# A two-layer hybrid trunk in three token groups instead of two, with mixers and pools set between the pieces of another group's FFN

**Trace summary.** One profiled execution on the slowest core, in us unless ns is written; L12 is line 12 of the kernel. 1 busy time (PEld: TensorE's weight loads), 2 busy tenths in 40 slices (PEclk: granted clock), 3 DMA queues, 4 the chain that ended last, 5 costly groups with the idle time before them and its releaser, 6 DMA issues.

```text
span 2414.3 us, 42425 instructions; the slowest of 8 cores (2411.5 to 2414.3 us)
## 1 busy us (share of the span) xinstructions
PE 2324.4 (96%) x15519; PEld 1478.1 (61%) x15536; DVE 899.7 (37%) x1810; ACT 628.2 (26%) x1448; POOL 291.0 (12%) x513
## 2 busy tenths in 40 slices
PE   6999999999999997999999999989999999979998
PEld 3555655666666665666656665556666666656665
DVE  3222587522242226222432238762223322362224
ACT  4111154311121114212231114432111211151111
POOL 1001143000100000001000013400000001030000
PEclk9999999999999998999999999999999999989999
DMA  7538432444444442434564534354443544334442
GB/s 166 82 60 139 62 44 42 72 78 75 75 70 80 72 78 45 97 67 77 106 150 68 91 58 72 55 71 71 70 70 54 97 68 72 54 62 80 68 73 75
DMA packets 68408, 184.96 MB, mean 77 GB/s; under 512 B 9616, under 2 KB 18256, under 8 KB 67920
## 3 DMA queue, kind: packets, MB, share of 16 engines
q0 software_dynamic: 53568, 157.34, 40.5%
q1 hardware_dynamic: 14640, 24.90, 3.5%
HBM read 329.58 MB, written 11.99 MB: 141 GB/s over the span
## 4 chain that ended last, share of the span: by engine, by line
PE 85%; DVE 8%; issue 3%; ACT 2%; DMA 1%; DVEq 0%; ACTq 0%; SPq 0%; POOL 0%; POOLq 0%
PE ps_gupair L311 68%; PE ps_bk L311 17%; DVE sb_hT L708 2%; DVE sb_st L807 1%; DVE sb_rp L775 1%; DMA sb_wring<-wgu 1%; DVE sb_xs L882 1%; DMA sb_xs<-xin 0%; DVE sb_reg L833 0%; DVE sb_xs L716 0%; DVEq L281 0%; DVE sb_ovl L757 0%; DVE sb_xs L682 0%; ACT sb_sqr L533 0%; DVE sb_rp L771 0%
## 5 line engine op out<-in xcount | busy, mean ns | idle before, releaser
L311 PE MATMUL ps_gupair<-sb_hT,sb_wring 128*128 128x384 bf16 (+4 forms) x8688 | 1338.9, 317 | 8.7 <-DVE sb_hT L708 4.8
L311 PEld LDWEIGHTS ps_gupair<-sb_hT,sb_wring 128*128 128x128 bf16 x8688 | 852.6, 98 | 490.3 <-issue 21.8
L675 DVE TENSOR_TENSOR sb_ovl<-sb_rp,ps_gupair 128x384 bf16<-128x384 f32 (+4 forms) x528 | 279.2, 529 | 971.6 <-PE ps_gupair L311 967.2
L526 ACT ACTIVATE sb_rp<-ps_gupair 128x384 f32<-128x384 f32 (+4 forms) x528 | 248.2, 470 | 994.3 <-PE ps_gupair L311 994.0
L311 PE MATMUL ps_bk<-sb_ovl,sb_wring 128*128 128x384 bf16 (+4 forms) x2312 | 374.5, 315 | 2.0 <-DVE sb_xs L876 2.0
L311 PE MATMUL ps_gupair<-sb_ovl,sb_wring 128*128 128x384 bf16 (+4 forms) x2312 | 374.4, 315 | 1.1 <-DVE sb_xs L876 0.5
L311 PEld LDWEIGHTS ps_bk<-sb_ovl,sb_wring 128*128 128x128 bf16 x2312 | 226.1, 98 | 127.5 <-issue 3.2
L311 PEld LDWEIGHTS ps_gupair<-sb_ovl,sb_wring 128*128 128x128 bf16 x2312 | 226.1, 98 | 126.3 <-issue 1.7
L910 POOL DMA_DIRECT2D sb_wring<-wgu x176 | 93.6, 533 | 1208.8 <-PE ps_gupair L311 1068.3
L545 ACT ACTIVATE sb_rp<-sb_xs 128x384 f32<-128x384 f32 (+4 forms) x168 | 84.2, 501 | 430.5 <-DVE sb_xs L682 430.3
L708 DVE SCALAR_TENSOR_TENSOR sb_hT<-sb_xs,sb_cst,ps_bk 128x384 bf16<-128x384 f32 (+4 forms) x280 | 148.7, 584 | 28.7 <-ACT ps_bk L555 28.5
(11 more groups left out here) (122 smaller groups left out, 824.3 us busy)
## 6 DMA issues: line engine op xcount, KB each, us to landing
sb_wring<-wgu POOLq DMA_DIRECT2D x176, 512.0 KB, 5.9
sb_wring<-wd POOLq DMA_DIRECT2D x128, 352.0 KB, 5.4
sb_wring<-wmi POOLq DMA_DIRECT2D x46, 256.0 KB, 5.6
sb_wring<-wmo POOLq DMA_DIRECT2D x16, 256.0 KB, 4.5
sb_xs<-xin SPq DMA_DIRECT2D x4, 768.0 KB, 17.7
y_main<-sb_xs SPq DMA_DIRECT2D x8, 384.0 KB, 2.5
sb_xs<-xin SPq DMA_DIRECT2D x4, 400.0 KB, 7.7
sb_xs<-xin SPq DMA_DIRECT2D x1, 1536.0 KB, 6.3
```

The costliest lines, as they stand in the source:

```text
L311: return self.e.matmul(out, lhsT=lhsT, rhs=rhs, start=start, stop=stop)
L526: self.e.activation(out=M.rp[:, sl.i, 0:n], in_=M.bank[ug.i][:, 0:n], func=AF.Silu).then_inc(S.silu.h, S.silu.tick((g.i, f, j, s.idx)))
L675: self.e.tensor_tensor(out=M.aT[:, j, s.c0:s.c1], in0=M.rp[:, sl.i, 0:n], in1=M.bank[uu.i][:, 0:n], op=ALU.mult).then_inc(S.a.h, S.a.tick( ...
```

**Old kernel.**

| what | value |
|---|---|
| time, median of 3 runs | 2417.15 us (lowest 2416.19 us) |
| the profiled execution: its time, and the span of its slowest core | 2415.87 us, 2414.3 us |
| TensorE busy | 2324.4 us, 96% of the span |
| VectorE, ScalarE, GpSimd busy | 899.7, 628.2, 291.0 us |
| mean granted TensorE clock of the eight cores | 0.989 to 0.990 |
| chain that ended last | TensorE 85%, VectorE 8%, issue 3%, ScalarE 2%, DMA 1% |

**Reference program.**

```python
def rmsnorm(x, g):
    y = x * lax.rsqrt(jnp.mean(x * x, axis=-1, keepdims=True) + RMS_EPS)
    return y * g
def swiglu(x, w_gate, w_up, w_down):            # 1024 -> 2816 -> 1024
    return (jax.nn.silu(x @ w_gate) * (x @ w_up)) @ w_down
...
for layer in range(2):
    x = x + 0.5 * swiglu(rmsnorm(x, g[0]), ...)
    h = rmsnorm(x, g[1])
    if layer == 0:
        q, k, v, gate_b, gate_c, hc = jnp.split(h @ mix_w_in, SPLITS, axis=-1)
        q, k = rope(q, pos), rope(k, pos)       # x1*cos - x2*sin, x2*cos + x1*sin
        att = window_attention(q, k, v, sink)   # 8 query heads, 2 key heads of 64
        conv = causal_dwconv(gate_c * hc, conv_w)
        mix = concat([att, gate_b * conv]) @ mix_w_out
    else:
        mix = pool_mixer(h, pool_w) * pool_scale   # trailing means over 2, 4, 8, 16 rows
    x = x + mix
    x = x + 0.5 * swiglu(rmsnorm(x, g[2]), ...)
return rmsnorm(x, final_gain)
```

**Patch.** There are three groups of 784, 704 and 768 tokens, of two pieces each; the pieces keep the sizes that they had. Activations and norm outputs have two buffers, so that two groups are in work: while one is in an FFN, a generator yields the steps of the other's mixer, pool or first norm, and a few of them are put after every gate, up, or half of a down row, at a rate that spreads them over 100 such places. The ring shrinks to 11264 columns. Silu is formed from a tanh: ScalarE makes tanh(x/2), VectorE (tanh + 1) * gate and then the product with up, and the factor 0.25 instead of 0.5 follows at the residual. Queries and keys are projected once, with the halves of several heads gathered in one tile; VectorE forms the rotated halves and DMAs of SyncE move them to their heads' partitions. All norms add their squares on VectorE and need one matmul of ones per piece. The last group's pool has no other group beside it.

```diff
-TG = 1168
+TG = 784
+TB = 704
 SW = 400
 TCORE = 2256
-RB = 17024
+RB = 11264
 NWK = 24
-NSQ = 8
+TICKS = 100
...
-    Grp(0, 0, 1168, 128, 144, 1168, None, (0, 400, 784, 1168), (0, 1, 2)),
-    Grp(1, 1168, 1088, 0, 0, 1024, (1024, 1088), (0, 384, 768, 1088), (3, 0, 1)),
+    Grp(0, 0, 784, 128, 144, 784, None, 400, 0, 0),
+    Grp(1, 784, 704, 0, 0, 640, (640, 704), 384, 1, 640),
+    Grp(2, 1488, 768, 0, 0, 768, None, 384, 0, 1280),
...
+        self.xs = [sb("xs0", (KC, TG), F32), sb("xs1", (KC, TB), F32)]
+        self.hT = [sb("hT0", (KC, 16 + TG), BF16), sb("hT1", (KC, 16 + TB), BF16)]
+        self.aT = sb("aT", (NJ, TG), BF16)
         self.wr = sb("wring", (RB,), BF16)
...
     def evac(self, g, f, j, s, ug, uu, sl):
+
         M, S, n = self.M, self.S, s.n
         self.wait_rel(sl)
         self.wait_ge(S.gate, (g.i, f, j, s.idx))
-        self.e.activation(out=M.rp[:, sl.i, 0:n], in_=M.bank[ug.i][:, 0:n], func=AF.Silu).then_inc(S.silu.h, S.silu.tick((g.i, f, j, s.idx)))
-
-    def square(self, nm, s, k, sl, n):
-        M, S = self.M, self.S
-        self.wait_x(nm.g, nm.ni, s, k)
-        if n >= NSQ:
-            self.wait_ge(S.sums, n - NSQ)
-        self.e.activation(out=M.sqr[:, sl, 0:s.n], in_=M.X(s, k), func=AF.Square).then_inc(S.sq.h, S.sq.tick(("slot", n)))
-
-    def square_first(self, nm, s):
-        M, S, g = self.M, self.S, nm.g
-        self.wait_x(g, nm.ni, s, 0)
-        self.e.activation(out=M.rp[:, s.idx, 0:s.n], in_=M.X(s, 0), func=AF.Square).then_inc(S.sq.h, S.sq.tick((g.i, nm.ni, s.idx, 0)))
-
-    def square_add(self, nm, s, k, sl, n, before):
+        self.e.activation(out=M.rp[:, sl.i, 0:n], in_=M.bank[ug.i][:, 0:n], func=AF.Tanh, scale=0.5).then_inc(S.tanh.h, S.tanh.tick((g.i, f, j, s.idx)))
...
     def evac(self, g, f, j, s, ug, uu, sl):
+
         M, S, n = self.M, self.S, s.n
-        self.wait_ge(S.silu, (g.i, f, j, s.idx))
-        self.wait_ge(S.up, (g.i, f, j, s.idx))
-        if g.i == 1 and f == 1:
-            self.wait_ge(S.cvo, "out")
-        if f == 3:
-            self.wait_ge(S.z, (g.i, 2, KC - 1))
-        self.e.tensor_tensor(out=M.aT[:, j, s.c0:s.c1], in0=M.rp[:, sl.i, 0:n], in1=M.bank[uu.i][:, 0:n], op=ALU.mult).then_inc(
-            S.a.h, S.a.tick((g.i, f, j, s.idx)))
+        t, key = M.rp[:, sl.i, 0:n], (g.i, f, j, s.idx)
+        self.wait_ge(S.tanh, key)
+        self.wait_ge(S.gate, key)
+        self.e.scalar_tensor_tensor(out=t, in0=t, scalar=1.0, in1=M.bank[ug.i][:, 0:n], op0=ALU.add, op1=ALU.mult).then_inc(S.silu.h, S.silu.tick(key))
+        self.wait_ge(S.silu, key)
+        self.wait_ge(S.up, key)
+        self.e.tensor_tensor(out=M.aT[:, j, s.c0:s.c1], in0=t, in1=M.bank[uu.i][:, 0:n], op=ALU.mult).then_inc(S.a.h, S.a.tick(key))
...
+    def square_add(self, nm, s, k, t, sl, n):
+
         M, S, g = self.M, self.S, nm.g
-        c = slice(0, s.n)
-        self.wait_ge(S.sq, (g.i, nm.ni, s.idx, k))
+        key = (g.i, nm.ni, s.idx)
+        acc = M.R(s)
+        self.wait_ge(S.sq, key + (0,))
+        self.wait_ge(S.sq, key + (k,))
         if k > 1:
-            self.wait_ge(S.part, (g.i, nm.ni, s.idx, k - 1))
-        if k < KC - 1:
-            self.e.tensor_tensor(out=M.rp[:, s.idx, c], in0=M.rp[:, s.idx, c], in1=M.rp[:, 3, c], op=ALU.add).then_inc(
-                S.part.h, S.part.tick((g.i, nm.ni, s.idx, k)))
-        else:
+            self.wait_ge(S.part, key + (k - 1,))
+        out = acc
+        if k == KC - 1:
             if n >= NSQ:
                 self.wait_ge(S.sums, n - NSQ)
-            self.e.tensor_tensor(out=M.sqr[:, sl, c], in0=M.rp[:, s.idx, c], in1=M.rp[:, 3, c], op=ALU.add).then_inc(
-                S.part.h, S.part.tick(("slot", n)))
-
-    def h(self, nm, s, k, u):
+            out = M.sqr[:, sl, 0:s.n]
+        self.e.tensor_tensor(out=out, in0=acc, in1=M.tq[:, t.i, 0:s.n], op=ALU.add).then_inc(S.part.h, S.part.tick(key + (k,)))
...
+    def rope_a(self, g, t, s, u, r0):
+
         M, S, n = self.M, self.S, s.n
         self.wait_rel(r0)
         self.wait_ge(S.cos, g.i)
-        self.wait_ge(S.prj, (g.i, "a", j, s.idx))
-        self.e.tensor_tensor(out=M.rp[:, r0.i, 0:n], in0=M.bank[u.i][:, 0:n], in1=M.cosT[:, s.c0:s.c1], op=ALU.mult).then_inc(
-            S.rpm.h, S.rpm.tick((g.i, j, s.idx, 0)))
-
-    def rope_sin(self, g, j, s, u, r0, r1):
+        self.wait_ge(S.prj, (g.i, "a", t, s.idx))
+        self.e.tensor_tensor(out=M.mr[:, r0.i, 0:n], in0=M.bank[u.i][:, 0:n], in1=M.cosT[:, s.c0:s.c1], op=ALU.mult).then_inc(
+            S.rpm.h, S.rpm.tick((g.i, t, s.idx, 0)))
+
+    def rope_b(self, g, t, s, ua, ub, r0, r1, st):
+
         M, S, n = self.M, self.S, s.n
-        dst = M.kT[:, 128 + s.c0:128 + s.c1] if j == 8 else M.qT[:, j, s.c0:s.c1]
+        a, b = M.bank[ua.i][:, 0:n], M.bank[ub.i][:, 0:n]
+        x, y = M.mr[:, r0.i, 0:n], M.mr[:, r1.i, 0:n]
+        cos, sin = M.cosT[:, s.c0:s.c1], M.sinT[:, s.c0:s.c1]
+        key = g.i, t, s.idx
         self.wait_rel(r1)
         self.wait_ge(S.sin, g.i)
-        self.wait_ge(S.prj, (g.i, "b", j, s.idx))
-        self.e.tensor_tensor(out=M.rp[:, r1.i, 0:n], in0=M.bank[u.i][:, 0:n], in1=M.sinT[:, s.c0:s.c1], op=ALU.mult).then_inc(
-            S.rpm.h, S.rpm.tick((g.i, j, s.idx, 1)))
-        self.wait_ge(S.rpm, (g.i, j, s.idx, 1))
-        self.e.tensor_tensor(out=dst, in0=M.rp[:, r0.i, 0:n], in1=M.rp[:, r1.i, 0:n], op=ALU.add).then_inc(
-            S.rope.h, S.rope.tick((g.i, j, s.idx)))
-
-    def k_out(self, s, r0, r1):
-        M, S = self.M, self.S
-        c = slice(896 - s.c0, 1088 - s.c0)
-        self.e.tensor_tensor(out=M.kv32[:, :], in0=M.rp[:, r0.i, c], in1=M.rp[:, r1.i, c], op=ALU.add).then_inc(S.rope.h, S.rope.tick("kv32"))
+        self.wait_ge(S.prj, (g.i, "b", t, s.idx))
+        self.e.tensor_tensor(out=y, in0=b, in1=sin, op=ALU.mult).then_inc(S.rpm.h, S.rpm.tick(key + (1,)))
+        self.wait_ge(S.rpm, key + (1,))
+        self.wait_rel(st)
+        self.e.tensor_tensor(out=M.rst[:, st.i, 0, 0:n], in0=x, in1=y, op=ALU.subtract).then_inc(S.rpm.h, S.rpm.tick(key + (2,)))
+        self.wait_ge(S.rpm, key + (2,))
+        self.e.tensor_tensor(out=x, in0=b, in1=cos, op=ALU.mult).then_inc(S.rpm.h, S.rpm.tick(key + (3,)))
+        self.e.tensor_tensor(out=y, in0=a, in1=sin, op=ALU.mult).then_inc(S.rpm.h, S.rpm.tick(key + (4,)))
+        self.wait_ge(S.rpm, key + (4,))
+        self.e.tensor_tensor(out=M.rst[:, st.i, 1, 0:n], in0=x, in1=y, op=ALU.add).then_inc(S.rope.h, S.rope.tick(key))
...
+    def rope_b(self, g, t, s, ua, ub, r0, r1, st):
+
+        M, S, n = self.M, self.S, s.n
+        sem = S.qmv[t, s.idx]
+        for i in range(2):
+            if i == 0:
+                self.wait_ge(S.rpm, (g.i, t, s.idx, 2))
+            else:
+                self.wait_ge(S.rope, (g.i, t, s.idx))
+            for o, h in enumerate(PAIRED[t]):
+                p = 64 * (h // 4) + 32 * i
+                self.e.dma_start(out=M.qT[p:p + 32, h % 4, s.c0:s.c1], in_=M.rst[32 * o:32 * o + 32, st.i, i, 0:n]).then_inc(
+                    sem.h, sem.tick(g.i, 16))
...
+    def step(self):
+        while self.line:
+            if next(self.line[0], self) is not self:
+                return True
+            self.line.popleft()
+        return False
...
+    def beside(self, *gens):
+        self.side.put(*gens)
+        self.block += 1
+        self.steps = 0
+        if self.block < len(self.lengths):
+            self.rate, self.credit = self.lengths[self.block] / TICKS, 0.0
+    def tick(self):
+        self.credit += self.rate
+        if self.urgent.step():
+            return
+        for _ in range(2):
+            if self.credit < 1:
+                return
+            self.credit -= 1
+            if self.side.step():
+                self.steps += 1
+    def drain_side(self):
+        while self.side.step():
+            self.steps += 1
+        if self.block >= len(self.lengths):
+            self.lengths.append(self.steps)
...
+        def step(j, s, w):
+            p = 2 * (self.count("gu") % 2)
+            key = g.i, f, j, s.idx
+            ug, uu = self.bank(p), self.bank(p + 1)
+            sl = self.slot(self.rps, self.count("sg") % 4)
+            U.gate(g, f, j, s, w, ug)
+            self.tick()
+            U.up(g, f, j, s, w, uu)
+            U.evac(g, f, j, s, ug, uu, sl)
+            ug.rel, uu.rel, sl.rel = (S.silu, key), (S.a, key), (S.a, key)
+            self.tick()
         ws = {}
...
+        for s in subs:
             for j in range(JH):
...
+                if s.idx == 0:
                     ws[j] = get(j)
...
+                step(j, s, ws[j])
+                if s.idx == 1:
                     free(ws[j], j)
...
         for j in range(JH, NJ):
             w = get(j)
             for s in subs:
...
+                step(j, s, w)
             free(w, j)
...
+        half = 4
+        for m in range(half):
+            w = getd(m)
+            for s, ns in zip(subs, nxt.subs):
+                row(m, s, ns, w)
```

(240 more changed lines are left out.)

1247 lines of the change are left out of this document (487 added, 760 removed).

**Effect.** Run time went up by 4.9%.

Two executions took 2532.92 and 2534.38 us, against 2415.55 to 2417.15 us before: a ratio of 1.0486, 95% interval [1.0455, 1.0516]. Two more (2672.74 and 2790.56 us), and one of the kernel before (2830.06 us), ran with a die at a lower clock and are left out of every comparison here. The profiled one took 2534.38 us, its slowest core 2532.8 us.

The account below looks back on a forecast made before the run. The prediction took TensorE as the bound: 2415.9 - 41 - 38 - 62 = 2275 us, plus 30 us of new waits, gave 2305 us, range 2255 to 2375 us.

Parts of the forecast that it names:

- 41 and 38 us of TensorE work: On TensorE: 240 matmuls for rotated q and k copies go, 41 us; 118 sums-of-squares matmuls go, 38 us.
- 62 us of pauses: TensorE's pauses in mixers, pools and norms, now with FFN matmuls between their steps: all 62 us counted as gone.
- 30 us of new waits: Allowance for conv tiles in the shorter ring and for chains of softmax and rotated parts: 30 us in all.
- An engine with over half its time free can hide: On VectorE: one more operation per evacuation, 528 x 0.53 = 280 us, would be hidden in its free time.
- The short ring: Conv tiles are held while FFN tiles pass and loading stops: 12 sets allowed 2 us each, a third of a landing.
- The third load of the weights: Three loads of the weights instead of two would raise an FFN's DMA share from 0.49 to about 0.7.
- the 46.3 us before the sums: TensorE's pauses before the sums of squares, 46.3 us, counted among the 62 us that would go.
- The way to the other side: The slower outcome: 2275 + 185 = 2460 us; slower by over 2% was given a chance of 0.06.
- 71 us for a blocking ring: If the ring really blocks: a full 5.9 us landing for each of 12 sets of conv tiles, 71 us.
- 114 us for late engines: If some 570 side steps each stop TensorE 0.2 us because in-order VectorE and ScalarE are late: 114 us.

**Why the prediction was wrong.**

The forecast was 2305 us, from 2415.9 us less 41 and 38 us of TensorE work and 62 us of pauses, plus 30 us of new waits. The kernel took 2534 us. **The main cause: TensorE pauses while the mixers run beside the FFN.** Its pauses in the mixers were 24 us before and are 119 us in the three blocks that hold a mixer now, and the granted clock in these blocks is 0.95, 0.96 and 0.98, where the mixers before had 1.00. At 292.0, 305.4 and 294.8 us of length that is, by estimate, another 33 us of full-speed time. These 95 + 33 = 128 us are more than the whole loss of 117 us. The mixers' length agrees: they take 427 us, where the 339.9 us of before less the 41 us of removed work would have been 299, again 128 us more.

- *The removed work was right.* The sums of squares take 13.6 us instead of 50.9 (37 us, 38 forecast), and 341 matmuls are gone in the trace where 358 were counted off. What the rotated copies alone gave back (41 us by the forecast) wasn't measured.
- *"The other 62 us of pauses are gone" is the step that failed.* The forecast took it that FFN matmuls between the steps of a mixer, pool or norm would cover every wait there; in the mixers the waits grew instead, from 24 to 119 us. An FFN matmul between two steps of a mixer doesn't by itself cover the second's wait. The steps follow each other after as few as 8 FFN matmuls, 1.3 to 1.5 us in the timeline, while the evacuation they need stands in the in-order queues of VectorE and ScalarE with those of the FFN, behind products that themselves wait for TensorE. In one wait followed in the timeline, TensorE lost 2.28 us before the conv's bank came free, with VectorE busy only 53% of that block. The FFN holds four of the eight PSUM banks during gate and up, so that the conv's three projections share one bank and the attention's transposes and products another; before, a mixer could use all eight. That the banks are the root is argued from the code and not tried.
- *The spacing counts, and no one bad place.* Putting the same steps on 75 places of a block instead of 100 took the kernel to 2583 us, 50 us more, and the pauses of the mixer blocks from 119 to 144 us. Two empty steps between the conv's gated product, which frees the conv's bank, and the next projection into that bank removed its 32.8 us wait and gave 25 us, with the pauses still at 96 us. Empty steps behind each rotated piece took 17 us off the waits for rope's banks, other waits grew, and the kernel took 9 us more. With empty steps at both places the mixer blocks took 895.9 us for 892.2. Putting the mixer's steps ahead of the FFN's evacuation gave 29 us and left 101.5 us of pauses. So order explains a part, and many of the waits change places. Whether wider spacing would end them wasn't tried.
- *"An engine with over half its time free can hide" the second VectorE operation:* true of an FFN alone, 0.226 us a token for 0.224 before; not true beside a mixer. Without this operation (and so without a part of the silu, and with the gate's bank free earlier) the kernel took 2486 us, 48 us less, and 94 of the 119 us of pauses stayed. The share of busy time, 53% in the first mixer block, said nothing of how late VectorE answered.
- *The short ring was priced well:* TensorE waited 18.7 us for FFN tiles, where 24 us had been allowed (for conv tiles). The third load of the weights took the DMA share of an FFN from 0.49 to 0.67; about 0.7 was forecast. Not in the sum were 12.4 us before the pool's weights, which no longer go through the ring, and 17.9 us in which VectorE waited for the staging slots of the rotated parts.
- *The clock was missing from the sum.* Its mean fell from 0.989 to 0.974: 0.026 x 2532.8 - 0.011 x 2414.3 = 39 us of full-speed time, an estimate. TensorE was busy 2300.3 us, 55 us more than 2324.4 - 79, and the clock can account for most of that.
- *Two stretches outside the mixers.* The x of the third group is loaded when its buffer's last store has ended; ScalarE stands before the square of it, and the FFN's tanh behind. With that square (and that of the second group) twelve steps later, the block took 161.1 us instead of 180.3. And the last group's pool, counted among the covered, has nothing beside it: in 40 us TensorE paused 22.7 us, at a clock of 0.73. (Of the 46.3 us before the sums that the forecast counted as gone, 12.1 us lay in the first 40 us of the kernel, whose pauses it kept.)
- The way to the other side that the forecast named, 71 us for a blocking ring and 114 us for late engines, gave 2460 us: the ring cost a quarter of its 71 us, and late engines took about 101 of the 119 us in the mixer blocks alone (119.3 less 13.6 us for FFN tiles and 4.2 us for moved queries), near the 114 us. So the mechanism that decided was named and nearly priced, but given a chance of 0.06 and left out of the sum; the half clock, which no term held, came on top.

The pauses as a whole (232.5 us; 58 forecast) and the busy time (55 us over) make up 229 us, the distance from 2305 to 2534. What the mixers would cost with more PSUM banks or over more FFN blocks stays open.

The Trainium skill, in "Perfetto Trace Analysis" under "Optimization Strategy", says that interleaving regimes may improve performance where the most-contended engine changes between them. In this trace it didn't: the mixers took 427 us beside the FFN and 339.9 us by themselves. By busy time TensorE led in the mixers of before too (154.3 of 164.3 and 161.2 of 175.6 us; VectorE 123.9 and 131.9 us), so that little was to be won. The same page, under "Matmuls", wants independent matmul groups to rotate through different PSUM banks so that the evacuation of one overlaps the next one's matmuls. The trace fits that: TensorE waited 32.8 us for the one bank of the conv's three projections. More banks weren't tried.

**What to carry to other kernels.**

Before work is put between the matmuls of another stage, look at what the stage lost by itself: here 24 us of pauses in the mixers stood to be won, and the interleaving brought 119. Price a step that is put between by the time until its evacuation answers through the queue that it shares, not by that engine's busy share, and set against it the matmul time to the next step; if it is shorter, the next step waits. Empty steps at one place make the others denser when the number of places is fixed: here the two empty steps behind the gated product ended a wait of 32.8 us and left 96.3 us of pauses where 86.5 would have been expected.

**What the runs showed of the hardware that was not expected.**

The clock was lower where TensorE paused more, though not in step with it. In the mixers of before, with 10.0 and 14.4 us of pauses in 164 and 176 us, the granted clock was 1.00. In the three mixer blocks, with 34.0, 51.2 and 34.1 us in 292 to 305 us, it was 0.95, 0.96 and 0.98. With empty steps behind rope and the gated product one of these blocks, with 47.7 us of pauses in 312.3, had 0.92. One fall in the timeline after: 8 matmuls of 384 columns, which took 1.47 us in the timeline further up, take 2.72 us behind a wait of 4.41 us. The granted clock after that wait is 0.50, which is 1.2 GHz, where 1.00 is 2.4 GHz:

```profile
251.21 2.72 PE L345 MATMUL ps_bk<-sb_hT,sb_wring 128*128 128x384 bf16 x8 [4.41 <-DVE sb_side L790]
```
```profile
251.20:255.00 3.80, 3.79 (x12) 1.79 (x13) 3.35 (x8) 0.00 (x0) 0.00 (x0) 0.50 0.22 59
```

Small transfers can land late, and an engine that waits for one holds up more than its own step. That 4.41 us wait goes back to the rotated keys: SyncE issues their 8 transfers of some 24 KB, and the step of VectorE that writes the next staging slot waits for one of them, with the rest of the rotation and the FFN's evacuations behind it:

```profile
236.40 4.97 SPq L1133 DMA_DIRECT2D sb_kT<-sb_side  x8
...
249.38 0.56 DVE L787 TENSOR_TENSOR sb_side<-sb_side 128x384 bf16<-128x384 f32 x1 [4.67 <-DMA sb_kT<-sb_side]
```
```profile
DMA to landing us min/median/max: 2.7/3.3/8.5
```
```profile
245.30:251.20 5.90, 1.50 (x10) 0.72 (x9) 1.61 (x4) 0.00 (x0) 0.00 (x0) 0.91 0.99 170
```

The issues take 0.62 us each, and the landings come 2.7 to 8.5 us behind them (the second view is of these 8 transfers). From 245.3 to 251.2 us the DMA engines were busy 99% of the time, while tiles of weights were being loaded; that this made the landing late fits, but no run tried it. In the whole execution VectorE waited 17.9 us for staging slots (11.7 for keys, 6.2 for queries), so a part of the price of the third load of the weights may lie there.
